# Weight remainders on VectorE alone in an eight-core decoder step

**Profile.** One profiled execution on the slowest core, in us unless ns is written; L12 is line 12 of the kernel. 1 busy time (PEld: TensorE's weight loads), 2 busy tenths in 40 slices (PEclk: granted clock), 3 DMA queues, 4 the chain that ended last, 5 costly groups with the idle time before them and its releaser, 6 DMA issues.

```text
span 241.4 us, 4486 instructions; the slowest of 8 cores (239.6 to 241.4 us)
## 1 busy us (share of the span) xinstructions
PE 229.3 (95%) x1768; PEld 207.9 (86%) x1768; DVE 171.8 (71%) x341; ACT 124.8 (52%) x184; POOL 40.9 (17%) x29
## 2 busy tenths in 40 slices
PE   8899999999998999999999999998999999998980
PEld 8899989988996699999988698994898877898970
DVE  0399999972898689799988768974883824582426
ACT  2597875013745596504575696238925229662110
POOL 0000010055004201725403005002405300000000
PEclk9999999999999999999999999999999999999997
DMA  4999967723440238586340501810552650078602
GB/s 95 305 227 314 322 215 185 262 81 109 133 129 3 87 105 203 180 255 145 95 168 0 167 10 26 235 36 5 172 173 78 159 202 3 0 210 288 227 1 88
DMA packets 13001, 34.39 MB, mean 142 GB/s; under 512 B 2356, under 2 KB 5172, under 8 KB 12980
## 3 DMA queue, kind: packets, MB, share of 16 engines
q1 hardware_dynamic: 10532, 25.62, 34.2%
q0 software_dynamic: 2304, 8.39, 12.7%
q10 hardware_dynamic: 144, 0.10, 0.3%
HBM read 33.02 MB, written 1.08 MB: 141 GB/s over the span
## 4 chain that ended last, share of the span: by engine, by line
PE 67%; DMA 9%; DVE 8%; issue 7%; ACT 3%; SPq 3%; POOL 1%; POOLq 0%; ACTq 0%
PE ps L1275 15%; PE ps L1276 14%; PE ps L1277 14%; PE ps L1302 5%; PE ps L1354 5%; DMA xraw<-in_xT 5%; DMA wo_raw<-in_w_out 4%; PE ps L1456 3%; PE ps L1403 3%; DVE sq L797 2%; DVE xl L792 2%; SPq L477 2%; PE ps L1483 2%; PE ps L1416 2%; PE ps L1370 1%
## 5 line engine op out<-in xcount | busy, mean ns | idle before, releaser
L1275 PE MATMUL ps<-xh,wh 128*128 128x342 f32 x216 | 71.0, 329 | 0.7 <-ACT ti L732 0.4
L1276 PE MATMUL ps<-xl,wh 128*128 128x342 f32 x216 | 69.0, 319 | 0.0
L1277 PE MATMUL ps<-xh,wl 128*128 128x342 f32 x216 | 68.9, 319 | 0.0
L1275 PEld LDWEIGHTS ps<-xh,wh 128*128 128x128 f32 x216 | 40.7, 188 | 7.0 <-issue 6.0
L1276 PEld LDWEIGHTS ps<-xl,wh 128*128 128x128 f32 x216 | 40.7, 188 | 0.0
L1277 PEld LDWEIGHTS ps<-xh,wl 128*128 128x128 f32 x216 | 40.7, 188 | 0.0
L567 POOL TENSOR_TENSOR wl<-wraw,wh 128x1024 fp32r<-128x1024 f32 x9 | 22.4, 2491 | 62.2 <-ACT wh L605 62.1
L1354 PE MATMUL ps<-xo,wraw 128*128 128x130 f32 x192 | 23.7, 276 | 0.1
L1354 PEld LDWEIGHTS ps<-xo,wraw 128*128 128x128 f32 x192 | 22.8, 190 | 0.7 <-issue 0.5
L884 DVE TENSOR_TENSOR full<-ps,rstd 128x342 f32<-128x342 f32 x24 | 12.2, 509 | 9.7 <-PE ps L1277 9.5
L605 ACT ACTIVATE wh<-wraw 128x1024 fp32r<-128x1024 f32 x9 | 9.5, 1051 | 17.0 <-DMA wraw<-in_w_in 17.0
(11 more groups left out here) (226 smaller groups left out, 413.2 us busy)
## 6 DMA issues: line engine op xcount, KB each, us to landing
wraw<-in_w_in SPq DMA_DIRECT2D x21, 512.0 KB, 5.4
xraw<-in_xT SPq DMA_DIRECT2D x8, 513.0 KB, 10.2
wo_raw<-in_w_out SPq DMA_DIRECT2D x8, 512.0 KB, 10.1
x_own<-in_x_own SPq DMA_DIRECT2D x1, 520.0 KB, 16.7
av<-in_c_restart SPq DMA_DIRECT2D x1, 513.0 KB, 5.7
wraw<-in_w_in SPq DMA_DIRECT2D x4, 128.0 KB, 7.4
wraw<-in_w_in SPq DMA_DIRECT2D x2, 256.0 KB, 9.8
wraw_first<-in_w_in SPq DMA_DIRECT2D x1, 512.0 KB, 19.4
```

Of the source, the lines that this page charges most:

```text
L1275: pe.matmul(out, wh[i][:, k, :], xh[:, k, cols], start=start, stop=False)
L1276: pe.matmul(out, wh[i][:, k, :], xl[:, k, cols], start=False, stop=False)
L1277: return pe.matmul(out, wl[i][:, k, :], xh[:, k, cols], start=False, stop=stop)
```

**Old kernel.**

| what | value |
|---|---|
| time, median of 3 runs | 242.55 us (242.01 to 243.5) |
| the profiled execution's own time | 243.21 us |
| its span on the slowest core | 241.4 us (all cores: 239.6 to 241.4) |
| TensorE busy | 229.3 us (95%) |
| VectorE busy | 171.8 us (71%) |
| ScalarE busy | 124.8 us (52%) |
| GpSimd busy | 40.9 us (17%) |
| mean granted TensorE clock, slowest core | 0.993 |

**Task.**

```python
u = rms_norm(x, ln_pre) @ w_in
qa, ka, va, ga, xb, gb, qc, kc, vc, gc = jnp.split(u, offsets, axis=-1)
a = diff_attn(qa, ka, va)                     # differential attention
b = rg_lru(causal_conv(xb), ...)              # convolution, block-diagonal gates, scan
c = dilated_attn(qc, kc, vc)                  # dilated windows
y = concat([a * silu(ga), b * silu(gb), c * silu(gc)]) @ w_out
out = x + rms_norm(y, ln_post)
```

**Change tried.** VectorE now makes the remainders of all weight tiles, each behind its eviction of a third (or second) chunk, where GpSimd made nine of them; GpSimd only gathers. The x tiles become one array with padded rows, from which VectorE takes the own columns; the separate load of the own columns moves from the start to behind the last weight load, and is waited for in the last additions. The third and fourth score steps, `("sA", 2)` and `("sA", 3)`, come one projection chunk later, and many other steps are moved in AFTER.

```diff
...
 CW = TW // 3
 OWN0 = S - P
 OW = TW - OWN0
+XROW = TW + 6
 HA, DKA = 4, 32
 HC, DHC = 4, 64
 HCA = 2 * HA
...
 AFTER = {
-    ("qa0", 0): [("gather", 2)],
-    ("xb0", 0): [("par", 0)],
-    ("qa1", 0): [("sA", 0), ("dg", 0), ("kout", "ka1")],
...
-    ("va0", 2): [("kout", "ka0"), ("prob", 1), ("conv", 0)],
-    ("gb0", 0): [("turn", 0)],
-    ("kc0", 0): [("turn", 1), ("rep", 0), ("kch", 0), ("vturn", "va0"), ("sA", 2)],
-    ("kc0", 1): [("gatef", 0), ("pv", 0), ("gatef", 1), ("kch", 1), ("gatef", 2), ("sA", 3), ("kch", 2)],
-    ("kc0", 2): [("sel", 0), ("lru1", 0), ("expA", 2), ("prob", 2), ("expA", 3)],
-    ("xb1", 0): [("gate", "gb0"), ("kch", 3), ("kch", 4)],
-    ("xb1", 2): [("prob", 3), ("kch", 5)],
-    ("qc1", 0): [("lru2", 0), ("kch", 6)],
-    ("kc1", 0): [("lru3", 0), ("turn", 2)],
-    ("kc1", 1): [("kout", "kc0")],
-    ("kc1", 2): [("conv", 1)],
-    ("xb2", 0): [("pack", 0), ("turn", 3), ("sC", 0), ("kch", 7), ("gate", "gb1"), ("dg", 1)],
-    ("xb2", 1): [("gatef", 3)],
-    ("xb2", 2): [("rep", 1), ("scale", 0), ("gatef", 4), ("scale", 1)],
-    ("gb2", 0): [("cch", 0), ("gatef", 5), ("lru1", 1)],
...
+    ("xb0", 2): [("gather", 2), ("gather", 0), ("sA", 0), ("par", 0)],
+    ("qa1", 0): [("dg", 0), ("kout", "ka1")],
...
+    ("va0", 2): [("rep", 0), ("turn", 0), ("prob", 1), ("vturn", "va0")],
+    ("gb0", 0): [("conv", 0)],
+    ("kc0", 0): [("turn", 1), ("kch", 0)],
+    ("kc0", 1): [("sA", 2), ("gatef", 0), ("gatef", 1), ("pv", 0), ("kch", 1), ("gatef", 2), ("kch", 2)],
+    ("kc0", 2): [("kch", 3), ("sel", 0), ("sA", 3), ("lru1", 0), ("expA", 2), ("prob", 2), ("expA", 3)],
+    ("xb1", 1): [("kch", 4), ("gate", "gb0")],
+    ("qc1", 0): [("kch", 5), ("lru2", 0), ("prob", 3), ("turn", 2)],
+    ("kc1", 0): [("lru3", 0), ("kout", "kc0")],
+    ("kc1", 2): [("pack", 0)],
+    ("gb1", 0): [("conv", 1)],
+    ("xb2", 0): [("sC", 0), ("kch", 6), ("kch", 7), ("gatef", 3), ("dg", 1)],
+    ("xb2", 1): [("gather", 10), ("turn", 3)],
+    ("xb2", 2): [("rep", 1), ("scale", 0), ("gatef", 4), ("scale", 1), ("cch", 0), ("gatef", 5)],
+    ("gb2", 0): [("rowmax", 0), ("lru1", 1), ("gate", "gb1")],
...
     ("xb3", 1): [("pv", 1), ("sden", 0), ("scale", 3), ("gatef", 6), ("gatef", 7), ("gatef", 8), ("kout", "kc1"),
...
     ("vc1", 1): [("svch", 7), ("lru2", 3)],
     ("vc1", 2): [("lru3", 3)],
...
 }
 SPLIT_LATER = [W_NO[n] for n in BIG if W_NO[n] >= 4]
 SPLIT_AT = {n: ([u for u in SPLIT_LATER if u == W_NO[n] + 1], [u for u in SPLIT_LATER if u == W_NO[n] + 2]) for n in BIG}
...
         STEPS.append(("big", (_n, _c)) if _n in BIG else ("own", _n))
         if _n in BIG and _c < 2:
             STEPS += [("wsplit", _u) for _u in SPLIT_AT[_n][_c]]
+        if _n in BIG and _c > 0:
+            STEPS += [("wlow", _u) for _u in SPLIT_AT[_n][_c - 1]]
         STEPS += AFTER.get((_n, _c), [])
 assert [t for k, t in STEPS if k == "wsplit"] == SPLIT_LATER
...
         v_end = top[0]
         a_base = top[0]
-        xraw = [at(f"xraw{k}", [P, TW]) for k in range(KT)]
+        x_all = at("x_all", [P, KT, XROW])
+        xraw = [x_all[:, k, 0:TW] for k in range(KT)]
         a_end = top[0]
         top[0] = a_base
         E = [at(f"E{i}", [P, S]) for i in range(4)]
...
             load_piece(1, 2)
             for k in range(4, KT):
                 load_x(k)
-            sync.dma_start(x_own[:], a["x_own"]).then_inc(x_own_in, 16)
             load_w(2)
             load_w(3)
...
                 sync.dma_start(vc[:, i, :], a["cache_c_v"][r, :]).then_inc(kvc_in, 16)
             sync.dma_start(o["conv_s"], a["state_conv"][1:3, :]).then_inc(misc_out, 16)
             job_complete(sync, ("stat", 2))
-            sync.wait_ge(xl_done, KT)
+            sync.wait_ge(xo_done, 1)
             sync.dma_start(av[:], a["c_restart"]).then_inc(restart_in, 16)
             for kind, arg in STEPS:
                 if kind == "wload":
                     load_w(arg)
+                    if arg == NT - 1:
+                        sync.dma_start(x_own[:], a["x_own"]).then_inc(x_own_in, 16)
                 if kind == "kout":
                     tile_ready(sync, arg)
...
                 ins.then_inc(pool_link, 1)
                 pool.wait_ge(pool_link, n_link[0])
-            def split_w(t):
-                pool.wait_ge(wh_done, BIG_NO[W_ORDER[t]] - 1)
-                i = W_SLOT[t]
-                pool.tensor_tensor(wl[i][:], wraw[i][:], wh[i][:].bitcast(F32), ALU.subtract).then_inc(wl_done, 1)
-
             def gather(i):
                 if RING_C <= i < NCH + RING_C:
...
             for kind, arg in STEPS:
-                if kind == "wsplit":
-                    split_w(arg)
                 if kind == "gather":
                     gather(arg)
                 if kind == "kch" and arg >= 1:
...
                 for i in SQUARES[k]:
                     add_square(i)
-            dve.wait_ge(x_own_in, 16)
-            dve.tensor_tensor(xo[:], x_own[:], small[:, G_PRE:G_PRE + KT].unsqueeze(2).to_broadcast([P, KT, OW]), ALU.mult)\
+            dve.tensor_tensor(xo[:], x_all[:, :, OWN0:TW], small[:, G_PRE:G_PRE + KT].unsqueeze(2).to_broadcast([P, KT, OW]), ALU.mult)\
                 .then_inc(xo_done, 1)
             dve.wait_ge(wh_done, 1)
             low(wl[3][:], wraw[3][:], wh[3][:], wl_first)
...
             for kind, arg in STEPS:
                 if kind == "big":
                     big(*arg)
+                if kind == "wlow":
+                    dve.wait_ge(wh_done, BIG_NO[W_ORDER[arg]] - 1)
+                    i = W_SLOT[arg]
+                    low(wl[i][:], wraw[i][:], wh[i][:], wl_done)
                 if kind == "own":
                     own(arg)
                 if kind == "gate":
...
                         sum_squares(arg)
                 if kind == "yend":
                     evacuated(dve, ("ystat", 0))
+                    dve.wait_ge(x_own_in, 16)
                     for n in range(KT - 4, KT):
                         evacuated(dve, ("y", n))
                     link(dve.reciprocal(yrs[:], yrs[:]))
```

More of the change, by code:

```diff
@@ L79 @@
 AFTER = {
-    ("qa0", 0): [("gather", 2)],
-    ("xb0", 0): [("par", 0)],
-    ("qa1", 0): [("sA", 0), ("dg", 0), ("kout", "ka1")],
-    ("va0", 0): [("gather", 0)],
-    ("va0", 1): [("sA", 1), ("expA", 0), ("prob", 0), ("expA", 1), ("gather", 1)],
-    ("va0", 2): [("kout", "ka0"), ("prob", 1), ("conv", 0)],
-    ("gb0", 0): [("turn", 0)],
-    ("kc0", 0): [("turn", 1), ("rep", 0), ("kch", 0), ("vturn", "va0"), ("sA", 2)],
-    ("kc0", 1): [("gatef", 0), ("pv", 0), ("gatef", 1), ("kch", 1), ("gatef", 2), ("sA", 3), ("kch", 2)],
@@ L99 @@
-    ("gb2", 0): [("cch", 0), ("gatef", 5), ("lru1", 1)],
[L100 to L103, removed]
-    ("xb3", 1): [("pv", 1), ("sden", 0), ("scale", 3), ("gatef", 6), ("gatef", 7), ("gatef", 8), ("kout", "kc1"),
-                 ("lru1", 2), ("gather", 12), ("svch", 0), ("lru2", 2)],
@@ new lines @@
+    ("qa1", 0): [("dg", 0), ("kout", "ka1")],
+    ("va0", 1): [("sA", 1), ("expA", 0), ("prob", 0), ("expA", 1), ("gather", 1), ("kout", "ka0")],
+    ("va0", 2): [("rep", 0), ("turn", 0), ("prob", 1), ("vturn", "va0")],
[3 more added lines that the diff above has]
+    ("kc0", 2): [("kch", 3), ("sel", 0), ("sA", 3), ("lru1", 0), ("expA", 2), ("prob", 2), ("expA", 3)],
@@ new lines @@
+    ("va1", 0): [("lru2", 1)],
+    ("va1", 1): [("smax1", 0), ("sC", 1), ("smax2", 0), ("scale", 2)],
+    ("va1", 2): [("smax3", 0), ("lru3", 1)],
+    ("xb3", 0): [("gather", 11), ("conv", 2), ("vturn", "va1"), ("gate", "gb2")],
+    ("xb3", 1): [("pv", 1), ("sden", 0), ("scale", 3), ("gatef", 6), ("gatef", 7), ("gatef", 8), ("kout", "kc1"),
+                 ("lru1", 2), ("gather", 12), ("svch", 0)],
+    ("xb3", 2): [("svch", 1), ("lru2", 2), ("turn", 4)],
+    ("ga0", 0): [("lru3", 2), ("gather", 13), ("svch", 2), ("ms", 0)],
@@ L114 @@
+    ("vc0", 0): [("fac", 0)],
+    ("vc0", 1): [("fT", 0), ("gate", "ga0"), ("svch", 3), ("gather", 14)],
+    ("ga1", 0): [("svch", 4), ("svC", 0), ("conv", 3), ("vturn", "vc0")],
+    ("vc1", 0): [("gate", "ga1"), ("pv", 2), ("gatef", 9), ("svch", 5), ("fR", 0), ("svch", 6), ("woload", 0),
+                 ("gate", "gb3"), ("gatef", 10), ("gatef", 11), ("lru1", 3), ("mix", 0)],
     ("vc1", 1): [("svch", 7), ("lru2", 3)],
     ("vc1", 2): [("lru3", 3)],
-    ("gc0", 0): [("vturn", "vc1"), ("turn", 5), ("svsum", 0)],
@@ L117 @@
-    ("gc1", 0): [("gate", "gc0"), ("gate", "gc1"), ("sms", 0), ("pv", 3), ("smix", 0), ("smix", 1), ("xback", 0),
-                 ("mix", 1), ("yahead", 0), ("yahead", 1), ("yahead", 2), ("gather", 15)],
+    ("gc0", 0): [("vturn", "vc1"), ("turn", 5), ("svsum", 0), ("xback", 0)],
+    ("gc1", 0): [("gate", "gc0"), ("gate", "gc1"), ("sms", 0), ("pv", 3), ("smix", 0), ("smix", 1), ("mix", 1),
+                 ("yahead", 0), ("yahead", 1), ("yahead", 2), ("gather", 15)],
 }
```

**Estimate beforehand.** The prediction took TensorE to bound the kernel, so only its waits could be won. Its sum was 242.55 - 1.4 + 0.7, about 241.8 us, range 240.2 to 245.0 us.

**Effect.** Slower: a run takes 3.1% more time than it did.

The changed kernel took 250.01 us (median of 4 runs, 249.16 to 251.11) against 242.38 us before: ratio 1.031, 95% interval 1.0283 to 1.0338. The cores spread, too: spans of 239.6 to 241.4 us before, of 242.0 to 249.3 us after. Each ratio is estimated from runs in the chip's fast state alone (of the runs told here one, with the remainders back on GpSimd, was in the slow one), so it can differ a little from the quotient of the medians.

The account below looks back on a forecast made before the run.

Parts of the forecast that it names:

- TensorE bounds the kernel: Whole kernel: TensorE is busy 229.3 of 241.4 us at full clock, none of its work is removed, only waits can go.
- the order on VectorE: A remainder stands behind VectorE's third-chunk eviction, about 0.65 plus 1.22 us after the chunk's end; TensorE often has 1.8 us between.
- late at four or five of the nine remainders: Strongest way to the other side: each late remainder stops TensorE about 1 us, giving 246 us; slower by over 1%: 0.20.
- The size of a stop: At a late remainder on VectorE, TensorE was claimed to stop for about 1 us each time.
- nine remainders add 11.0 us to VectorE: On VectorE: one remainder of 1024 columns takes 1.22 us, so nine add 11.0 us to its 171.8 us.
- some 5.5 us come back: On VectorE: a scan, a diagonal and a third operation, stretched beside GpSimd's subtraction, shorten again; VectorE ends near 177 us.
- 1.4 us are won: TensorE's waits between first and last stage: 1.2 us for a turned value tile and 0.2 us for GpSimd's remainder go.
- 0.5 to 1 us given back in small waits: At remainders now made on VectorE, TensorE was expected to lose 0.5 to 1 us, entered in the sum as 0.7.

**Why the prediction was wrong.**

The prediction was 241.8 us, about no change, in a range of 240.2 to 245.0; the kernel took 250.01 us against 242.38.

**The main cause.** The load of the second attention mask, 512 KB, follows one softmax step in the order of work. The change moves that step past a projection tile, and the mask lands in SyncE's queue between two weight loads. It has a 4 by 32 row pattern and goes through about a quarter of the DMA engines, so the next weights came into use 16.0 us after their issue, against 6.8 us with the mask out of their way. TensorE stopped for 4.4 us on the slowest core and for 1.5 to 4.3 us on the others. With the mask load put back early alone, the changed kernel took 243.25 us (ratio to before 1.0013, interval 0.9989 to 1.0037). With the mask load made late alone, the kernel before took 251.86 us (ratio 1.0353, interval 1.029 to 1.0416). With the load left late but in 128 rows, the changed kernel took 244.03 us (ratio 1.0046, interval 1.0024 to 1.0068): the form makes most of the loss, and a small rest stays unexplained.

**That TensorE bounds the kernel, so that only its waits can change: held.** Its busy time went from 229.3 to 230.7 us on the slowest cores. On the core that is slowest after, it had been 229.1 us: 1.6 us more, what the stretch at half the clock, told below, added.

**That the order on VectorE is what may hurt, with 0.5 to 1 us of small waits, or 246 us if VectorE is late at four or five of the nine remainders: this step failed.** TensorE did stop ahead of a remainder made on VectorE. But VectorE had idled 4.3 us for ScalarE's high part, and ScalarE 9.8 us for the weights. With the remainders back on GpSimd and the rest as changed, the kernel still took 249.8 us. With the mask early, no remainder on VectorE made TensorE wait. The prediction followed the steps of the compute engines and put the transfers that hang on a moved step at nothing, without a reason. The late mask load is where the time went.

**The size of a stop was also taken too small.** After the 4.4 us without a matmul TensorE ran on, and the granted clock stood at 0.50 for 3.2 us, the lower of its two levels (1.2 and 2.4 GHz). Matmuls then began 0.28 us apart and not 0.157 us, some 1.6 us more. On that core the span grew by 8.1 us, from 241.2 to 249.3; the longer wait for the remainder (4.4 against 0.4 us) and the clock make 5.6 of it. Most of the rest is in smaller waits: 1.0 us more for the output weights, 0.7 more for a high part of x at the start, and the two new waits told below, 1.7 us, less the 1.2 us that went.

**That nine remainders add 11.0 us to VectorE and some 5.5 us come back, 177 us in all: held.** They took 11.0 us, the mean scan fell from 2768 to 2296 ns, and VectorE's busy time was 176.2 us. These compare the slowest cores of the two runs, which are different ones; the core that is slowest after had no stretched scan before, and its VectorE went from 172.8 to 176.2 us.

**That 1.4 us are won and 0.5 to 1 us given back in small waits: the gain came, the price was too small, and for another reason.** The 1.2 us wait for the turned value tile went. But the moved steps brought new ones: 1.0 us for the first probability tile, which is now turned before the gate projection and not after it, and 0.7 to 0.8 us for the third convolution. Neither is a wait for a remainder. With the mask load put back early, so that only the other moves count, no gain is left: the ratio is 1.0013, with 1 inside its interval.

**What to carry to other kernels.**

When a step is moved, list every queue that walks the same list, the DMA queue too: a load that hangs on the step moves with it, and may come to stand ahead of one that is urgent. When a trace blames an engine, follow that engine's own idle time back until a wait ends at something that was busy; here it took three steps, from TensorE to the weights. And look at the DMA share while a late transfer lands: a low share with work queued can mean that the transfer ahead goes through few engines. Here its form cost more than its bytes: laid out as 128 rows it let the next weights come 6.3 us earlier, while the same bytes out of their way altogether gave 2.9 us more (9.7 and 6.8 us from issue to use).

**What the runs showed of the hardware.**

A load whose access pattern has an outer dimension of 4 kept the hardware queue at 27.6% of the 16 engines (115 to 119 us of the changed kernel), and at 22.9% where no weights were queued behind it (98 to 102 us, with the mask put back early); as 128 rows, the same bytes ahead of the same weights let these land 6.3 us earlier (9.7 against 16.0 us from issue to use). The Trainium skill, page "DMA: Bandwidth & Descriptors", section "Why a DMA increments its semaphore by 16 and not by 1", has the rule: the number of engines is the largest up to 16 that divides the slowest dimension of both access patterns. By it the mask takes 4 engines, a quarter; the trace agrees with its 22.9 and 27.6%.

GpSimd's subtraction beside VectorE stretched single VectorE operations: a scan of 2.30 us took 4.18 us before, and with GpSimd only gathering the four scans averaged 2.296 us. Which of the two was held went by which began first. On the five cores of the kernel before where the subtraction was already running, the scan took 4.18 to 4.19 us. On the two where the scan began first, it took 2.29 to 2.30 us, and the subtraction 4.02 and 3.71 us instead of 2.4. On the eighth core they did not overlap, and took 2.29 and 2.37 us. The Trainium skill, page "GPSIMD Engine Reference", in its table of specifications, says that GpSimd shares its SBUF interfaces with VectorE, with contention where a VectorE instruction has two SBUF inputs. The scan has two, and this trace agrees.
